# Scaling arriving pieces first, and summing the second half's squares in one ones matmul, in the opening of a residual block

**Profile.** How to read it: one execution, slowest core, us unless ns; L and a number is a source line. 1 busy time by engine, 2 the same in 40 slices (tenths; PEclk the granted TensorE clock), 3 DMA queues, 4 the chain that set the end, 5 groups by cost and what they waited for, 6 DMA issues and landing times.

```text
span 1438.7 us, 22783 instructions; the slowest of 8 cores (1436.1 to 1438.7 us)
## 1 busy us (share of the span) xinstructions
PE 1410.5 (98%) x6932; PEld 654.6 (45%) x6932; DVE 831.2 (58%) x1310; ACT 446.2 (31%) x778; POOL 304.3 (21%) x312
## 2 busy tenths in 40 slices
PE   6999999999999999999999999999999999999996
PEld 2444444444444444444444444444444444444456
DVE  4877676655455555457665665465546554564347
ACT  3622222222222234332332332232223222322263
POOL 2500000000000036520330340033003300330054
PEclk9999999999999999999999999999999999999999
DMA  9744425544455587525354354444444444444436
GB/s 222 166 87 89 89 49 103 91 78 78 85 96 86 116 199 155 96 43 102 67 106 91 68 96 88 86 84 91 88 86 87 89 88 89 88 89 89 88 61 234
DMA packets 27332, 143.24 MB, mean 100 GB/s; under 512 B 3152, under 2 KB 3408, under 8 KB 13648
## 3 DMA queue, kind: packets, MB, share of 16 engines
q0 software_dynamic: 19872, 124.79, 46.6%
q1 hardware_dynamic: 7344, 16.99, 3.6%
HBM read 249.77 MB, written 8.39 MB: 179 GB/s over the span
## 4 chain that ended last, share of the span: by engine, by line
PE 96%; DMA 2%; DVE 1%; issue 0%; POOL 0%; ACT 0%; DVEq 0%; ACTq 0%; POOLq 0%
PE ps L574 95%; DMA arena<-x_t 2%; PE ps L608 1%; DVE arena L1415 0%; POOL arena L2013 0%; POOL arena L2019 0%; DVE arena L1326 0%; DVE arena L1319 0%; DVE arena L1168 0%; ACT arena L1816 0%; DVE arena L980 0%; DVE arena L1029 0%; ACT arena L1789 0%; DVE arena L1388 0%; ACT ps L1593 0%
## 5 line engine op out<-in xcount | busy, mean ns | idle before, releaser
L574 PE MATMUL ps<-arena 128*128 128x512 bf16 (+1 forms) x6480 | 1382.0, 376 | 15.4 <-DMA arena<-wpack 5.1
L574 PEld LDWEIGHTS ps<-arena 128*128 128x128 bf16 x6480 | 632.7, 98 | 760.7 <-issue 38.7
L1029 DVE TENSOR_TENSOR arena<-arena 128x1024 bf16<-128x1024 bf16 (+1 forms) x384 | 267.1, 697 | 5.3
L2001 POOL DMA_DIRECT2D arena<-wpack x105 | 56.9, 543 | 804.2 <-PE ps L574 720.2
L1714 ACT COPY ps<-ps 128x512 f32<-128x512 f32 x116 | 66.2, 570 | 317.5 <-PE ps L574 285.4
L1186 DVE TENSOR_TENSOR arena<-ps,arena 128x512 f32<-128x512 f32 x108 | 74.7, 691 | 132.4 <-PE ps L574 132.0
L1694 ACT COPY ps<-ps 128x512 f32<-128x512 f32 x116 | 66.1, 570 | 259.0 <-PE ps L574 234.7
L1155 DVE TENSOR_TENSOR arena<-ps,arena 128x512 f32<-128x512 f32 x112 | 77.0, 688 | 62.4 <-PE ps L574 58.4
L1232 DVE TENSOR_TENSOR arena<-arena 128x512 bf16<-128x512 f32 x40 | 27.7, 692 | 132.2 <-ACT arena L1789 132.2
L1168 DVE TENSOR_TENSOR arena<-ps,arena 128x512 f32<-128x512 f32 x116 | 79.7, 687 | 36.0 <-PE ps L574 30.2
L2083 POOL TENSOR_TENSOR arena<-arena 128x512 f32<-128x512 f32 x40 | 61.4, 1535 | 51.4 <-DVE arena L1186 46.5
(11 more groups left out here) (109 smaller groups left out, 591.2 us busy)
## 6 DMA issues: line engine op xcount, KB each, us to landing
arena<-wpack POOLq DMA_DIRECT2D x98, 1024.0 KB, 8.8
arena<-x_t POOLq DMA_DIRECT2D x8, 1024.0 KB, 28.1
arena<-x_t SPq DMA_DIRECT2D x16, 512.0 KB, 6.4
out<-arena SPq DMA_DIRECT2D x32, 256.0 KB, 3.1
arena<-wpack POOLq DMA_DIRECT2D x8, 768.0 KB, 6.9
arena<-wpack POOLq DMA_DIRECT2D x16, 320.0 KB, 4.2
arena<-wpack POOLq DMA_DIRECT2D x8, 256.0 KB, 19.0
arena<-x_t SPq DMA_DIRECT2D x1, 128.0 KB, 2.7
```

The source lines that it names most:

```text
L574: ins = pe.matmul(out, lhs(k), rhs(k), start=(k == first), stop=(k == last), skip_group_check=True)
L1029: v.tensor_tensor(out=weight(n, name), in0=weight(n, a), in1=weight(n, c), op=op).then_inc(VD.h, VD.up("w", n, i))
L2001: g.dma_start(out=ba(RAW[wslot(n)], sz), in_=wpack[:, off:off + sz]).then_inc(LW[wslot(n)].h, LW[wslot(n)].up(n))
```

**Old kernel.**

| | before |
|---|---|
| median of the runs | 1440.52 us |
| the profiled execution's own time | 1440.26 us |
| its span on the slowest core | 1438.7 us |
| TensorE matmul busy | 1410.5 us (98%) |
| VectorE busy | 831.2 us (58%) |
| ScalarE busy | 446.2 us (31%) |
| GpSimd busy | 304.3 us (21%) |
| TensorE's waits from 0 to 160 us: for a DMA of weights | 5.1 us, once |
| for first norms on VectorE (L1326) | 3.4 us, once |
| for blocks scaled on VectorE (L1319) | 3.1 us, twice |
| for a square on ScalarE (L1634) | 2.5 us, once |
| TensorE busy from 0 to 60 us | 44.0 of 60 us |

**Reference program.**

```python
def rmsnorm(x, g):
    y = xf * lax.rsqrt(jnp.mean(xf * xf, axis=-1, keepdims=True) + EPS)
    return y * g

h = rmsnorm(x, norm1_g)
b_a, c_a, v_a, v_b, g_a, g_b = split(h @ w_in)       # 2048 -> 8192
u = causal_depthwise_conv(c_a * v_a, conv_w, conv_b)
y_a = (b_a * u) @ w_a_out
y_b = per_group_linear(trailing_mean(v_b) - v_b) * pool_scale
m = sigmoid(g_a + b) * y_a + sigmoid(g_b + b) * y_b
x = x + m @ w_o
x = x + swiglu(rmsnorm(x, norm2_g))
out = rmsnorm(x, final_g)                            # x: (4, 2048, 2048), float32
```

**Patch.** Piece 0 of x is loaded by SyncE, behind the parameters and ahead of the halo, and no longer by GpSimd. Scaling of a piece comes ahead of the squares, the halo's squares and the factor, on VectorE and ScalarE; in the second half ScalarE scales three blocks of each piece but the first, and VectorE one. The four sums of squares of the second half are added up on VectorE (`add_quad`), and one ones matmul sums them. GpSimd norms no blocks of the first half any more; VectorE norms all sixteen. TensorE takes the third unit in four parts as norms come, and runs 12 more matmuls on zeros at the start and 6 ahead of the fourth piece (`keep_warm`).

```diff
@@ -459,7 +459,7 @@
             return (h * NB + b) // 4
 
         def first_norm_on_gpsimd(h, b):
-            return b % 4 == 3 and h * NB + b != 15
+            return h == 1 and b % 4 == 3
 
 
         ring = [("sc1", h, b) for h, b in [(0, b) for b in range(NB)] + [(1, b) for b in range(NB)]
@@ -516,8 +516,9 @@
 
 
         def sync_program(sp):
+            sp.dma_start(out=prm[:, :], in_=prm_d[:, :]).then_inc(LC.h, LC.up("x"))
+            load_x(sp, 0)
             sp.dma_start(out=xh, in_=x_d[:, 0:XH]).then_inc(LH.h, LH.up("x"))
-            sp.dma_start(out=prm[:, :], in_=prm_d[:, :]).then_inc(LC.h, LC.up("x"))
             sp.dma_start(out=pos_sb[:, :], in_=pos16[:, :]).then_inc(LP.h, LP.up("x"))
 
 
@@ -556,6 +557,12 @@
                         OUT.h, OUT.up(h, b))
             sp.wait_ge(OUT.h, OUT.at(2, NB - 2))
 
+        def load_x(g, q):
+
+            h, b0 = divmod(q * 4, NB)
+            g.dma_start(out=xsv[:, h, b0:b0 + 4, :], in_=x_d[:, XH + q * 2048:XH + (q + 1) * 2048]).then_inc(
+                LX[q].h, LX[q].up("x"))
+
         def load_residual(sp, h, b0):
             s = residual_load(h, b0)
             sp.dma_start(out=x1v[:, h, b0:b0 + 2, :], in_=xv4[:, h, b0:b0 + 2, :]).then_inc(s.h, s.up("x"))
@@ -794,46 +801,48 @@
 
         def tensor_program(pe):
             pe.wait_ge(VD.h, VD.at("warmz"))
-            for _ in range(20):
-                pe.matmul(bank(5), warmz[:, 0:128], warmz, start=True, stop=True)
+            keep_warm(pe, 32)
 
             for q in range(4):
+                if q == 3:
+                    keep_warm(pe, 6)
                 pe.wait_ge(VD.h, VD.at("xs", 0, 4 * q + 3))
                 pe.wait_ge(AD.h, AD.at("xs", 0, 4 * q + 1))
                 plain(pe, 0, (0, 1), xmv(0), range(4 * q, 4 * q + 4), (0, q))
+                if q:
+                    first_ones(pe, q - 1)
+                plain(pe, 1, (2, 3), xmv(0), range(4 * q, 4 * q + 4), (0, q))
                 if q == 0:
                     pe.wait_ge(VD.h, VD.at("fold", 3))
                     ones_sum(pe, bank(7)[:, 0:16], sqh[:, 0:16], True, True).then_inc(MM.h, MM.up("hss"))
-                else:
-                    first_ones(pe, q - 1)
-                plain(pe, 1, (2, 3), xmv(0), range(4 * q, 4 * q + 4), (0, q))
             first_ones(pe, 3)
             pe.wait_ge(VD.h, VD.at("halo"))
             halo_rows(pe, 0, 7)
 
             for q in range(4):
-                pe.wait_ge(VD.h, VD.at("xs", 1, 4 * q + 2))
-                pe.wait_ge(AD.h, AD.at("xs", 1, 4 * q + 3))
+                pe.wait_ge(VD.h, VD.at("xs", 1, 4 * q + (3 if q == 0 else 0)))
+                pe.wait_ge(AD.h, AD.at("xs", 1, 4 * q + (1 if q == 0 else 3)))
                 plain(pe, 0, (4, 5), xmv(1), range(4 * q, 4 * q + 4), (1, q))
                 if q == 0:
                     pe.wait_ge(VD.h, VD.at("cv0", 0, 0))
-                else:
-                    second_ones(pe, q - 1)
                 plain(pe, 1, (0, 1), xmv(1), range(4 * q, 4 * q + 4), (1, q))
-            second_ones(pe, 3)
-
-            pe.wait_ge(VD.h, VD.at("sc1", 0, 15))
-            pe.wait_ge(GD.h, GD.at("sc1", 0, 11))
+
+            pe.wait_ge(VD.h, VD.at("cv0", 1, 0))
+            for q in range(4):
+                pe.wait_ge(VD.h, VD.at("sc1", 0, 4 * q + 3))
+                plain(pe, 2, (2, 3), hmv(0), range(4 * q, 4 * q + 4), (0, q))
             halo_rows(pe, 1, 6, 64)
             halo_rows(pe, 2, 6)
-            pe.wait_ge(VD.h, VD.at("cv0", 1, 0))
-            plain(pe, 2, (2, 3), hmv(0), range(16), (0,))
+            pe.wait_ge(VD.h, VD.at("hcv", 0))
+            pe.wait_ge(VD.h, VD.at("sqa", 3))
+            ones_sum(pe, bank(7), S1[:, 1, :], True, True).then_inc(MM.h, MM.up("ss", 1, 15))
             pe.wait_ge(VD.h, VD.at("cv0", 0, 1))
             plain(pe, 3, (4, 5), hmv(0), range(16), (0,))
-            pe.wait_ge(VD.h, VD.at("sc1", 1, 14))
-            pe.wait_ge(GD.h, GD.at("sc1", 1, 15))
             pe.wait_ge(VD.h, VD.at("cv0", 1, 1))
-            plain(pe, 2, (0, 1), hmv(1), range(16), (1,))
+            for q in range(4):
+                pe.wait_ge(VD.h, VD.at("sc1", 1, 4 * q + 2))
+                pe.wait_ge(GD.h, GD.at("sc1", 1, 4 * q + 3))
+                plain(pe, 2, (0, 1), hmv(1), range(4 * q, 4 * q + 4), (1, q) if q < 3 else (1,))
             pe.wait_ge(AD.h, AD.at("vb0", 1, 0))
             plain(pe, 3, (2, 3), hmv(1), range(16), (1,))
             for n in range(4, 16):
@@ -911,12 +920,9 @@
             pe.wait_ge(VD.h, VD.at("sqp4", 4 * q + 3))
             ones_sum(pe, bank(6), sqr[(4 * q + 3) % 5], q == 0, q == 3).then_inc(MM.h, MM.up("ss", 0, 4 * q + 3))
 
-        def second_ones(pe, q):
-
-            if q == 0:
-                pe.wait_ge(VD.h, VD.at("hcv", 0))
-            pe.wait_ge(GD.h, GD.at("sqs", 4 * q + 3))
-            ones_sum(pe, bank(7), sqr[(4 * q + 3) % 5], q == 0, q == 3).then_inc(MM.h, MM.up("ss", 1, 4 * q + 3))
+        def keep_warm(pe, n):
+            for _ in range(n):
+                pe.matmul(bank(5), warmz[:, 0:128], warmz, start=True, stop=True)
 
         def last_bank(i):
             p = PAR[N_DL - 1, 0]
@@ -1369,6 +1375,14 @@
             v.tensor_tensor(out=sqr[b % 5], in0=sqr[b % 5], in1=sqr[(b - 1) % 5], op=ALU.add).then_inc(
                 VD.h, VD.up("sqq", b))
 
+        def add_quad(v, q):
+
+            v.wait_ge(GD.h, GD.at("sqs", 4 * q + 3))
+            if q:
+                v.wait_ge(VD.h, VD.at("sqa", q - 1))
+            v.tensor_tensor(out=S1[:, 1, :], in0=sqr[(4 * q + 3) % 5], in1=S1[:, 1, :], op=ALU.add).then_inc(
+                VD.h, VD.up("sqa", q))
+
         def first_conv_taps(v, s, half):
             o = R3e[s][:, half * 512:half * 512 + 512]
             a, b = 16 + half * 512, 528 + half * 512
@@ -1439,6 +1453,16 @@
             v.tensor_tensor(out=sqr[b % 5], in0=sqr[b % 5], in1=sqr[(b - 2) % 5], op=ALU.add).then_inc(
                 VD.h, VD.up("sqp4", b))
 
+        def fold_halo_squares(v):
+
+            for i, w in enumerate((128, 64, 32, 16)):
+                if i == 0:
+                    v.wait_ge(AD.h, AD.at("sqh"))
+                else:
+                    v.wait_ge(VD.h, VD.at("fold", i - 1))
+                v.tensor_tensor(out=sqh[:, 0:w], in0=sqh[:, 0:w], in1=sqh[:, w:2 * w], op=ALU.add).then_inc(
+                    VD.h, VD.up("fold", i))
+
         def halo_norm(v):
             v.tensor_tensor(out=xh3, in0=xh3, in1=prm[:, G1:G1 + 16].unsqueeze(2).to_broadcast([128, 16, 16]),
                             op=ALU.mult).then_inc(VD.h, VD.up("xh"))
@@ -1459,38 +1483,51 @@
             v.memset(warmz, 0.0).then_inc(VD.h, VD.up("warmz"))
             v.memset(ones[:, :], 1.0).then_inc(VD.h, VD.up("ones"))
 
-            for i, w in enumerate((128, 64, 32, 16)):
-                if i == 0:
-                    v.wait_ge(AD.h, AD.at("sqh"))
-                else:
-                    v.wait_ge(VD.h, VD.at("fold", i - 1))
-                v.tensor_tensor(out=sqh[:, 0:w], in0=sqh[:, 0:w], in1=sqh[:, w:2 * w], op=ALU.add).then_inc(
-                    VD.h, VD.up("fold", i))
             v.wait_ge(LC.h, LC.at("x"))
             for q in range(4):
                 for b in (0, 2, 3):
                     scale_for_first(v, 0, 4 * q + b)
+                if q == 0:
+                    fold_halo_squares(v)
                 first_squares(v, q)
                 if q == 0:
                     halo_norm(v)
                 elif q == 1:
                     pool_counts(v)
             first_conv_in(v, 0, 0, 1)
+            for b in (0, 2, 3):
+                scale_for_first(v, 1, b)
             first_conv_in(v, 1, 0, 3)
+            for b in (0, 1, 2):
+                first_norm(v, 0, b)
             first_halo_in(v, 0, 7, 0)
-
-            for q in range(4):
-                for b in (0, 2):
-                    scale_for_first(v, 1, 4 * q + b)
-                if q:
-                    second_pair(v, q - 1)
-                for b in ((0, 1, 2), (4, 5), (6, 8), (9, 10, 12, 13, 14, 15))[q]:
-                    first_norm(v, 0, b)
+            scale_for_first(v, 1, 4)
+            for b in (3, 4):
+                first_norm(v, 0, b)
+            scale_for_first(v, 1, 8)
+            for b in (5, 6):
+                first_norm(v, 0, b)
+            scale_for_first(v, 1, 12)
+            for b in (7, 8):
+                first_norm(v, 0, b)
+            second_pair(v, 0)
+            for b in (9, 10, 11):
+                first_norm(v, 0, b)
+            add_quad(v, 0)
+            for b in (12, 13):
+                first_norm(v, 0, b)
+            second_pair(v, 1)
+            for b in (14, 15):
+                first_norm(v, 0, b)
+            add_quad(v, 1)
+            first_conv_factor(v, 0, 0)
+            second_pair(v, 2)
+            first_conv_factor(v, 1, 0)
+            add_quad(v, 2)
             second_pair(v, 3)
             first_conv_in(v, 0, 1, 5)
-            first_conv_factor(v, 0, 0)
+            add_quad(v, 3)
```

(44 more changed lines are left out.)

**After the run.** The kernel now needs 1.5% more time.

The changed kernel takes 1462.54 us (median of 6 runs, 1461.3 to 1463.07), the kernel before 1440.68 us beside it: a ratio of 1.0154, 95% interval 1.0138 to 1.017. Ratios here leave out executions in which a die ran longer at a lower clock: one of the changed kernel's six (1461.3 us), 7 of the 47 in the experiments, and 10 of the 43 of the kernel before (1475.9 to 1731.3 us), which so comes to a low clock now and then without the change.

The account below looks back on a forecast made before the run. TensorE sets the end, so its waits and half speed in the first 100 us count: 8 us early, less 3.5 us at unit 4, leaves 4.7 us; with part of DMA's 1 us, 5 us off 1440.5: 1435.5 us, range 1432 to 1440.

Parts of the forecast that it names:

- Most waits of TensorE's first 60 us: TensorE up to the third and fourth units: removed waits, slow clock and ones sums together save some 9 us.
- a wait at unit 4: TensorE at unit 4's seventh product, waiting for VectorE's weight sums: about 3.5 us of the 8 us gained come back.
- I reckon the last sum near 63 us: Second half's factor: the last sum of squares ends near 63 us, so the factor hardly moves.
- The ring of five buffers for the squares: Second half's squares still pass through five buffers over ScalarE, VectorE and GpSimd, whose add takes 1.27 us.
- the norms of half two start near 65.5 us, as before: Start of the second half's norms, behind the last sum: near 65.5 us, unchanged; VectorE almost solid from there.
- The lost time of the second half's start: TensorE at the second half's start: 3.40 us waiting for scaled blocks and 2.9 us of slow clock go.
- a forecast of 55 us: TensorE reaches the third and fourth units near 55 us.
- The new queue for piece 0: Start of the kernel, fed by DMA until x's fourth piece lands: brings that forward by perhaps 1 us.
- seventh product: Unit 4's product that needs VectorE's weight sums: started near 99.4 us before, can start near 94.7 us now.
- its way to the other side: New wait lowers the clock and piece 0's queue holds weights back: near 1442 us; slower by over 2% had 0.01.

**Why the prediction was wrong.**

The forecast was 1435.5 us, 1432 to 1440 us; the kernel takes 1462.54 us. Most waits of TensorE's first 60 us were to go, a part of the gain to come back as a wait at unit 4 (the fifth unit of weights, the first that needs sums of weights from VectorE), and 5 us to remain. That the result is still within 2%, to which a chance of 0.98 was given, is luck: no path of the prediction leads above 1442 us.

**The main cause.** The second half's squares are now added up to a single sum that is ready too late. TensorE reaches the ones matmul behind its halo matmuls at about 62.9 us and stops for 2.86 us, until VectorE has made the last add at 65.65 us. Its clock falls to half, and some 4 us after it is back at full speed it drops to 0.81, on most pairs of cores, until about 237 us. In that state 56 matmuls take 14.86 us and not 12.25 us, and TensorE falls from 2.0 us behind the kernel before to 24.6 us behind. With 18 matmuls filling that stop and nothing else changed, the state is gone and the kernel takes 1440.02 us; with zeros as their operands, 1439.93 us; with the last two adds left out, so that the sum is early and lacks eight blocks, 1437.15 us. The late sum, through the stop that it makes, is what costs the 22 us. Put into the kernel before, a stop ahead of the last ones matmul brings the same state, on one or two of four pairs, and 1474.19 us; a stop of 3 us behind it brings only half speed for some 5 us, and 1446.37 us. Why the place matters is not shown.

**The step that failed.** "I reckon the last sum near 63 us" was the term that was mis-sized: the last sum came at 65.65 us. The prediction did not set it beside the time at which TensorE would need it, either; by its own numbers that is near 63.7 us (my estimate: 55 us, then 32 matmuls of the third unit in some 6.9 us and the halo matmuls in 1.8 us), so that there would have been no stop. Two things make the sum late. The chain starts late, as VectorE adds the first pair of squares only behind nine first norms, at 49.06 us and not at 45.64 us; first the kernel before, then the changed one:

```profile
45.64 0.82 DVE L1369 TENSOR_TENSOR arena<-arena 128x512 f32<-128x512 f32 x1 [1.18 <-ACT arena L1634]
```

```profile
49.06 0.68 DVE L1375 TENSOR_TENSOR arena<-arena 128x512 f32<-128x512 f32 x1
```

And it is hardly faster from there: 15.0 us to the end of GpSimd's last sum, against 15.6 us, though GpSimd has no norms in between any more. The ring of five buffers for the squares, which the prediction named and then priced too low, holds it up: ScalarE's last squares wait on GpSimd for 2.17 and 1.79 us, and on VectorE's adds in between, by ScalarE's timeline of the changed kernel:

```profile
53.05 1.15 ACT L1671 ACTIVATE arena<-arena 128x512 f32<-128x512 f32 x2 [0.63 <-DVE arena L1383]
56.37 1.15 ACT L1671 ACTIVATE arena<-arena 128x512 f32<-128x512 f32 x2 [2.17 <-POOL arena L2065]
58.15 1.15 ACT L1671 ACTIVATE arena<-arena 128x512 f32<-128x512 f32 x2 [0.63 <-DVE arena L1383]
61.09 1.15 ACT L1671 ACTIVATE arena<-arena 128x512 f32<-128x512 f32 x2 [1.79 <-POOL arena L2065]
```

No run tried the two apart. So "the norms of half two start near 65.5 us, as before" fell with it: 69.39 us, of which 1.0 us is the ones matmul at half speed (2.05 us and not 1.02 us).

**What was right.** The lost time of the second half's start did go: 3.40 us of waiting became 0.54 us, the half speed behind it went, and 80 matmuls ran without a break from 43.91 us, so that the third unit began near 54.3 us (an estimate, 48 of them on), against a forecast of 55 us. The new queue for piece 0, priced at perhaps 1 us, gave 0.4 us by the first half's halo matmuls in the profiled executions (38.95 us, 39.35 us before). The gain's return as a wait at unit 4 was right as well, and is seen where the stop was filled: 4.07 us, against a forecast of 3.5 us.

**What was wrong even without the stop.** Of the 5 us, next to nothing was left in the run with the stop filled (a ratio of 0.9996, interval 0.9986 to 1.0006). The prediction kept 4.7 us behind the wait at unit 4, whose seventh product it had at 94.7 us (its own rows give 94.85 us). It began at 96.32 us, some 3 us earlier than before: the second half's norms started at 66.77 us there, and not at 65.5 us. Then 16 matmuls ran at half speed, 6.48 us against 3.61 us for 16 at full speed. The 2.9 us of that took the rest: at the next halo TensorE was at 102.64 us, and 102.84 us in the kernel before. The prediction had this lowered clock as its way to the other side, at 1442 us, and left it out of its sum. It saw no level below full speed that would outlast the stop by 160 us, and no number of the profile before showed one.

**What to carry to other kernels.**

Joining several small sums to one saves the consumer's time and makes it wait for the last of them: follow the producers' chain, buffer by buffer, from its first add to the end of the last, set that time beside the time at which the consumer arrives, and put work of the consumer that needs nothing of it in between. A stop of 3 us of TensorE is priced by the granted clock behind it, in the profiles of all cores, and not by its length; filling the stop with idle matmuls, of zeros even, is a cheap test. The same stop in another place may cost no more than itself and the half speed behind it (here 1446.37 us).

**What the runs showed of the hardware.**

The granted clock has a third level here, 0.81, that came behind a stop of TensorE and a return to full speed, held for about 162 us (75 to 237 us on the slowest core of the changed kernel) while TensorE was busy without a break, and then went, with TensorE still as busy. It comes by pairs of neighbouring cores: with the stop put into the kernel before, cores 4 and 5 were at 0.81 from 100 to 220 us, and core 7, on the same die, at 1.00.

The Trainium skill's page "TensorE: Matmul & The Clock Gate", Part 1, tells of a peak-current limiter that holds a whole die at 13/16 of the clock while dense matmuls last on three or more of its cores. The level agrees with the 0.81 of these traces. The extent does not: pairs, not dies, were held here; it let go under load; and the kernel before ran its profiled execution with all eight cores at a mean of 0.993 or more. The measurement decides.

In the stop, 18 matmuls on zeros kept the level away as well as 18 on real operands did: 1439.93 us against 1440.02 us.

Left open: what trips the level. The runs separate the place of the stop (ahead of the ones matmul or behind it) from its length and from what ran ahead of it, and no more; the other engines' load at the return to full speed is not enough alone, and how long it lasts was not tried.
